# A hybrid attention block on one core: products of the RWKV preparation regrouped beside the input units, and channel sums taken from a rounded part and a rest

## The edit

- The two low-rank products (decay, `a`) of a pair move into one step, step 1, with the two row halves of the array alternating; the norm sum moves to step 0.
- The norm sum and the bonus sum become products in float32r: their operand is split into a rounded part and a rest (`ksq_hi`/`ksq_lo`, `rk_hi`/`rk_lo`), and each half of the columns takes two matmuls.
- `ksq_hi` is a second Square on ScalarE, `rk_hi` a copy on VectorE, both rests are subtractions on GpSimd, at the begin and the end of its work on a pair.
- The pieces on the other engines move with their inputs: Square to step 3 of the pair before, the sigmoids to step 1, the exponentials to step 2, the running sum to step 1, the maximum and the reciprocal to step 0, and VectorE's sequence from `kkn` to `rkp` from step 2 to step 3.

The diff, without the allocation of the new semaphore and an address:

```diff
@@ -95,10 +95,10 @@
-PREP_PE = ["decay", "aaa", "norm"]
-PREP_ACT = ["sig", "ksq", "aaa", "inc", "inv", "exc", "rnorm"]
-PREP_DVE = ["csum", "max", "recip", "kkn", "a", "bneg", "b", "k_a", "kmod", "rk"]
-PREP_POOL = ["csum_x", "kk", "chunk", "r", "k"]
+PREP_PE = ["norm", "lora"]
+PREP_ACT = ["ksq", "ksq_hi", "sig", "aaa", "inc", "inv", "exc", "rnorm"]
+PREP_DVE = ["max", "recip", "csum", "kkn", "a", "bneg", "b", "k_a", "kmod", "rk", "rk_hi"]
+PREP_POOL = ["ksq_lo", "kk", "csum_x", "chunk", "r", "k", "rk_lo"]
...
@@ -341,6 +342,16 @@
+        blk_r = sb("blk_r", [P, P], F32R)
+        prep_end = cursor[0]
+        cursor[0] = ffn_at
+        ksq_lo = sb("k_sq_lo", [P, T], F32R)
+        rk_hi = sb("rk_hi", [P, T], F32R)
+        rk_lo = sb("rk_lo", [P, T], F32R)
+        assert cursor[0] <= kv_at
+        cursor[0] = vtok_at
+        ksq_hi = sb("k_sq_hi", [P, T], F32R)
+        cursor[0] = prep_end
...
@@ -664,23 +676,33 @@
             for t in (ar[:, 0], ar[:, 1], bt, kt, vv):
                 g.memset(t[:, :, 0:PAD], 0.0).then_inc(edge, 1)
             for p in range(PAIRS):
+                pool.wait_ge(prep_act, after(PREP_ACT, p, "ksq_hi"))
+                if p:
+                    pool.wait_ge(prep_pe, after(PREP_PE, p - 1, "norm"))
+                g.tensor_sub(ksq_lo[:], ksq[:], ksq_hi[:].bitcast(F32)).then_inc(prep_pool, 1)
+                pool.wait_ge(shifted, 2 + 3 * p + 2)
+                if p:
+                    pool.wait_ge(prep_dve, after(PREP_DVE, p - 1, "bneg"))
+                g.tensor_scalar(kkn[:], kp[p % 2][:], vcol[:, V_KK + p:V_KK + p + 1], None,
+                                ALU.mult).then_inc(prep_pool, 1)
                 pool.wait_ge(prep_dve, after(PREP_DVE, p, "csum"))
                 if p:
                     pool.wait_ge(prep_act, after(PREP_ACT, p - 1, "exc"))
-                    pool.wait_ge(prep_dve, after(PREP_DVE, p - 1, "bneg"))
                 g.tensor_sub(csum_x[:], csum[:], sig_w[:]).then_inc(prep_pool, 1)
-                pool.wait_ge(shifted, 2 + 3 * p + 2)
-                g.tensor_scalar(kkn[:], kp[p % 2][:], vcol[:, V_KK + p:V_KK + p + 1], None,
-                                ALU.mult).then_inc(prep_pool, 1)
                 pool.wait_ge(prep_act, after(PREP_ACT, p, "inc"))
                 g.tensor_copy(pc[:, p, :], p_inc[:, C - 1 - PAD::C]).then_inc(prep_pool, 1)
                 g.tensor_tensor(ar[:, 1, p, PAD:TP], rp[p % 2][:], p_inc[:], ALU.mult).then_inc(prep_pool, 1)
                 pool.wait_ge(prep_dve, after(PREP_DVE, p, "kmod"))
                 pool.wait_ge(prep_act, after(PREP_ACT, p, "inv"))
                 g.tensor_tensor(kt[:, p, PAD:TP], kmod[:], p_inv[:], ALU.mult).then_inc(prep_pool, 1)
+                pool.wait_ge(prep_dve, after(PREP_DVE, p, "rk_hi"))
+                if p:
+                    pool.wait_ge(bonus_pe, p)
+                g.tensor_sub(rk_lo[:], rkp[:], rk_hi[:].bitcast(F32)).then_inc(prep_pool, 1)
 
             pool.wait_ge(prep_pool, PAIRS * len(PREP_POOL))
             pool.wait_ge(bonus_dve, PAIRS)
+            pool.wait_ge(bonus_pe, PAIRS)
             pool.wait_ge(prep_act, after(PREP_ACT, PAIRS - 1, "rnorm"))
             pool.wait_ge(v_tp, PAIRS)
             g.memset(s_st[:], 0.0).then_inc(mix_zero, 1)
...
@@ -810,19 +832,22 @@
                     s_.activation(sg[:], sg[:], ACT.Sigmoid).then_inc(lora_act, 1)
                     act.wait_ge(vec_ok, 2)
                 q, step = divmod(u - 5, 4)
-                if q in range(PAIRS) and step == 0:
-                    act.wait_ge(prep_pe, after(PREP_PE, q, "decay"))
+                if q + 1 in range(PAIRS) and step == 3:
+                    act.wait_ge(shifted, 2 + 3 * (q + 1) + 2)
+                    if q >= 0:
+                        act.wait_ge(prep_dve, after(PREP_DVE, q, "recip"))
+                    for t in (ksq, ksq_hi):
+                        s_.activation(t[:], kp[(q + 1) % 2][:], ACT.Square,
+                                      scale=vcol[:, V_KK + q + 1:V_KK + q + 2]).then_inc(prep_act, 1)
+                if q in range(PAIRS) and step == 1:
+                    act.wait_ge(prep_pe, after(PREP_PE, q, "lora"))
                     if q:
                         act.wait_ge(prep_dve, after(PREP_DVE, q - 1, "k_a"))
                     s_.activation(halves(sig_w[:]), both(4), ACT.Sigmoid,
                                   bias=vcol[:, V_DB + q:V_DB + q + 1]).then_inc(prep_act, 1)
-                    act.wait_ge(shifted, 2 + 3 * q + 2)
-                    s_.activation(ksq[:], kp[q % 2][:], ACT.Square,
-                                  scale=vcol[:, V_KK + q:V_KK + q + 1]).then_inc(prep_act, 1)
-                if q in range(PAIRS) and step == 1:
-                    act.wait_ge(prep_pe, after(PREP_PE, q, "aaa"))
                     s_.activation(halves(a_gate[:]), both(6), ACT.Sigmoid,
                                   bias=vcol[:, V_AB + q:V_AB + q + 1]).then_inc(prep_act, 1)
+                if q in range(PAIRS) and step == 2:
                     if q:
                         act.wait_ge(prep_pool, after(PREP_POOL, q - 1, "k"))
                     act.wait_ge(prep_dve, after(PREP_DVE, q, "csum"))
...
@@ -830,7 +855,6 @@
                     s_.activation(p_inv[:], csum[:], ACT.Exp, scale=DEC).then_inc(prep_act, 1)
                     act.wait_ge(prep_pool, after(PREP_POOL, q, "csum_x"))
                     s_.activation(p_exc[:], csum_x[:], ACT.Exp, scale=-DEC).then_inc(prep_act, 1)
-                if q in range(PAIRS) and step == 2:
                     act.wait_ge(prep_dve, after(PREP_DVE, q, "recip"))
                     s_.activation(rnorm[:], rnorm[:], ACT.Sqrt).then_inc(prep_act, 1)
                 if 19 <= u < 23:
...
@@ -1081,6 +1105,7 @@
                              ALU.mult, ALU.add).then_inc(vec_ok, 1)
             dve.wait_ge(vec_ok, 2)
             dve.wait_ge(edge, 9)
+            v_.tensor_copy(blk_r[:], blk).then_inc(blk_ok, 1)
 
             n_shift = 0
             for u, (kind, f, p) in enumerate(ORDER):
...
@@ -1101,23 +1126,23 @@
                     n_shift += 1
                 lo_unit(dve, u + 2)
                 q, step = divmod(u - 5, 4)
+                if q - 1 in range(PAIRS) and step == 0:
+                    dve.wait_ge(bonus_pe, q)
+
+                    m = HALF - META
+                    v_.tensor_mul(bonus[:, q - 1, 0:m], psum[:, 6, META:HALF], vv[:, q - 1, C:C + m])
+                    v_.tensor_mul(bonus[:, q - 1, m:SEQ], psum[:, 7, 0:HALF], vv[:, q - 1, C + m:TP]).then_inc(bonus_dve, 1)
                 if q in range(PAIRS) and step == 0:
+                    dve.wait_ge(prep_pe, after(PREP_PE, q, "norm"))
+                    v_.tensor_scalar(halves(ksq[:]), both(4), 1e-24, None, ALU.max).then_inc(prep_dve, 1)
+                    dve.wait_ge(prep_dve, after(PREP_DVE, q, "max"))
+                    v_.reciprocal(rnorm[:], ksq[:]).then_inc(prep_dve, 1)
+                if q in range(PAIRS) and step == 1:
                     dve.wait_ge(prep_act, after(PREP_ACT, q, "sig"))
                     if q:
                         dve.wait_ge(prep_act, after(PREP_ACT, q - 1, "exc"))
                     v_.tensor_tensor_scan(csum[:], reset, sig_w[:], 0.0, ALU.mult, ALU.add).then_inc(prep_dve, 1)
-                if q - 1 in range(PAIRS) and step == 0:
-                    dve.wait_ge(bonus_pe, q)
-
-                    m = HALF - META
-                    v_.tensor_mul(bonus[:, q - 1, 0:m], psum[:, 6, META:HALF], vv[:, q - 1, C:C + m])
-                    v_.tensor_mul(bonus[:, q - 1, m:SEQ], psum[:, 7, 0:HALF], vv[:, q - 1, C + m:TP]).then_inc(bonus_dve, 1)
-                if q in range(PAIRS) and step == 1:
-                    dve.wait_ge(prep_pe, after(PREP_PE, q, "norm"))
-                    v_.tensor_scalar(halves(ksq[:]), both(4), 1e-24, None, ALU.max).then_inc(prep_dve, 1)
-                    dve.wait_ge(prep_dve, after(PREP_DVE, q, "max"))
-                    v_.reciprocal(rnorm[:], ksq[:]).then_inc(prep_dve, 1)
-                if q in range(PAIRS) and step == 2:
+                if q in range(PAIRS) and step == 3:
                     dve.wait_ge(prep_pool, after(PREP_POOL, q, "kk"))
                     dve.wait_ge(prep_act, after(PREP_ACT, q, "rnorm"))
                     v_.tensor_mul(kkn[:], kkn[:], rnorm[:]).then_inc(prep_dve, 1)
...
@@ -1129,6 +1154,7 @@
                     if q:
                         dve.wait_ge(prep_pool, after(PREP_POOL, q - 1, "k"))
                         dve.wait_ge(bonus_pe, q)
+                        dve.wait_ge(prep_pool, after(PREP_POOL, q - 1, "rk_lo"))
                     v_.tensor_scalar(kmod[:], a_gate[:], vcol[:, V_KA + q:V_KA + q + 1],
                                      vcol[:, NVEC + q:NVEC + q + 1], ALU.mult, ALU.add).then_inc(prep_dve, 1)
                     dve.wait_ge(prep_dve, after(PREP_DVE, q, "k_a"))
...
@@ -1136,6 +1162,8 @@
                     dve.wait_ge(prep_dve, after(PREP_DVE, q, "kmod"))
```

(70 more changed lines are left out.)

## What the kernel has to compute

```python
w_log = -jax.nn.softplus(-(decay_base + jnp.tanh(xw) @ decay_up)) - 0.5
decay = jnp.exp(-jnp.exp(w_log.astype(f32)))
a = jax.nn.sigmoid(aaa_base + xa @ aaa_up)
...
kk = heads(k * k_k)
kk = kk / jnp.maximum(jnp.sqrt(jnp.sum(kk * kk, axis=-1, keepdims=True)), 1e-12)
k = k * (1.0 + (a - 1.0) * k_a)
...
bonus = jnp.sum(rh * kh * r_k.astype(f32), axis=-1, keepdims=True) * vh
```

## The kernel as it stood

| | |
|---|---|
| median of 3 runs | 918.1 us (917.25 to 918.97) |
| profiled execution: its own time, its span | 915.49 us, 913.7 us |
| PE busy | 881.7 us, 96% of the span |
| PEld (weight loads) busy | 729.6 us, 80% |
| DVE busy | 470.4 us, 51% |
| ACT busy | 410.1 us, 45% |
| POOL busy | 65.6 us, 7% |
| chain that ended last, by engine | PE 91%, DVE 3%, ACT 2% |
| mean granted TensorE clock | 0.995 |

### Its profile

One profiled execution on the slowest core, in us unless ns is written; L12 is line 12 of the kernel. 1 busy time (PEld: TensorE's weight loads), 2 busy tenths in 40 slices (PEclk: granted clock), 3 DMA queues, 4 the chain that ended last, 5 costly groups with the idle time before them and its releaser, 6 DMA issues.

```text
span 913.7 us, 19005 instructions
## 1 busy us (share of the span) xinstructions
PE 881.7 (96%) x8257; PEld 729.6 (80%) x8257; DVE 470.4 (51%) x634; ACT 410.1 (45%) x572; POOL 65.6 (7%) x84
## 2 busy tenths in 40 slices
PE   4899999999999999999999999999999999999997
PEld 3899999876877788776787887888888888888886
DVE  5348767436676745636566554444444444422243
ACT  5335554449878765664354432233333222221231
POOL 1011212011010101022200000000000000000000
PEclk9999999999999999999999999999999999999999
DMA  9231223321111112131276512333333332232221
GB/s 286 81 93 56 84 70 93 115 72 37 37 38 38 38 50 60 38 127 47 69 215 210 174 47 85 99 92 92 92 92 92 92 92 92 93 115 93 93 93 69
DMA packets 109150, 83.34 MB, mean 91 GB/s; under 512 B 2910, under 2 KB 99464, under 8 KB 108824
## 3 DMA queue, kind: packets, MB, share of 16 engines
q1 hardware_dynamic: 109080, 82.29, 29.6%
HBM read 76.51 MB, written 5.77 MB: 90 GB/s over the span
## 4 chain that ended last, share of the span: by engine, by line
PE 91%; DVE 3%; ACT 2%; issue 1%; DMA 1%; SPq 0%; POOL 0%; POOLq 0%; DVEq 0%; ACTq 0%
PE psum L554 48%; PE psum L1747 17%; PE psum L1498 9%; PE psum L1535 6%; PE psum L1672 2%; PE psum L1403 1%; PE psum L1682 1%; PE psum L1790 1%; PE psum L1653 1%; PE psum L1701 1%; DMA w_raw<-in_w_in 1%; ACT w_hi L539 1%; DVE w_lo L544 1%; PE psum L1394 1%; PE psum L1464 0%
## 5 line engine op out<-in xcount | busy, mean ns | idle before, releaser
L554 PE MATMUL psum<-h_hi,w_hi 128*128 128x512 f32 (+1 forms) x736 | 233.6, 353 | 6.8 <-DVE w_lo L544 5.1
L554 PE MATMUL psum<-h_lo,w_hi 128*128 128x512 f32 (+1 forms) x736 | 231.1, 349 | 0.0
L554 PE MATMUL psum<-h_hi,w_lo 128*128 128x512 f32 (+1 forms) x736 | 229.9, 348 | 0.0
L554 PEld LDWEIGHTS psum<-h_hi,w_hi 128*128 128x128 f32 x736 | 129.3, 189 | 28.2 <-DVE w_lo L544 5.7
L544 DVE TENSOR_TENSOR w_lo<-w_raw,w_hi 128x1024 fp32r<-128x1024 f32 x69 | 85.4, 1238 | 127.1 <-ACT w_hi L539 127.1
L554 PEld LDWEIGHTS psum<-h_lo,w_hi 128*128 128x128 f32 x736 | 128.7, 189 | 18.8 <-issue 1.0
L554 PEld LDWEIGHTS psum<-h_hi,w_lo 128*128 128x128 f32 x736 | 129.0, 190 | 18.0
L1349 DVE TENSOR_TENSOR w_lo<-w_raw,w_hi 128x1024 fp32r<-128x1024 f32 x44 | 53.8, 1225 | 132.6 <-ACT w_hi L1026 132.6
L539 ACT ACTIVATE w_hi<-w_raw 128x1024 fp32r<-128x1024 f32 x70 | 73.8, 1055 | 79.4 <-PE psum L1747 63.0
L1026 ACT ACTIVATE w_hi<-w_raw 128x1024 fp32r<-128x1024 f32 x44 | 46.3, 1056 | 69.8 <-PE psum L554 69.8
L1747 PE MATMUL psum<-w_hi,act_hi 128*128 128x512 f32 x144 | 45.7, 389 | 0.0
(11 more groups left out here) (293 smaller groups left out, 1497.2 us busy)
## 6 DMA issues: line engine op xcount, KB each, us to landing
w_raw<-in_w_in SPq DMA_DIRECT2D x42, 512.0 KB, 3.9
w_raw<-in_w_g SPq DMA_DIRECT2D x22, 512.0 KB, 3.7
w_raw<-in_w_u SPq DMA_DIRECT2D x22, 512.0 KB, 3.7
w_raw<-in_w_d SPq DMA_DIRECT2D x22, 512.0 KB, 3.5
w_raw<-in_w_out SPq DMA_DIRECT2D x8, 512.0 KB, 5.5
kept_gates<-gate_raw SPq DMA_DIRECT2D x10, 256.0 KB, 2.7
sig_t<-kept_gates SPq DMA_DIRECT2D x10, 256.0 KB, 3.0
x_in<-in_x SPq DMA_DIRECT2D x4, 512.0 KB, 6.4
```

Source lines behind the costliest of these rows:

```text
L554: mm = nc.tensor.matmul(o, w[:, (w0 + i) * P:(w0 + i + 1) * P], xs[:, k, c0:c1], start=(n == 0), stop=(n == total - 1))
```

## Expected

TensorE was taken to set the end, so its waits are paid in full: 24.8 us waits + 6.8 clock - 9 saving = 22.6 us, a little less taken because the clock need not fall each time: 938 us, range 929 to 946.

## Timing with the edit

The kernel now needs 2.9% more time.

The changed kernel takes 943.93 us (943.07 to 945.84 in 4 runs), the kernel before 918.4 us beside it: a ratio of 1.0288, 95% interval 1.0268 to 1.0308. Forecast were 938 us, 929 to 946.

The account below looks back on a forecast made before the run.

Parts of the forecast that it names:

- The waits: TensorE before the bonus sum: about 5.6 us in each of four pairs, 24.8 us together with the norm sum's further waits.
- the sequence: VectorE's long sequence, moved one unit later behind the value unit: 9.6 us from the eviction to the end of rk_prod.
- a copy: New rounding copy after rk_prod, ahead of the bonus sum: some 0.6 us, an estimate.
- a subtraction on GpSimd: The rest of the bonus operand, computed on GpSimd after the copy: 1.32 us, as for k_t.
- the next unit: TensorE's unit of 48 split products, 0.24 us for two: TensorE arrives at the bonus sum after about 5.9 us.
- a further wait for the norm's operand: Norm sum in three pairs waits for its own rest, queued on GpSimd behind the other: 1.3 less 0.5 us each.
- The clock: Granted clock probably falls after each wait, as to 0.79 over 8 us earlier: 1.7 us lost, four times, 6.8 us.
- The saving: TensorE's small products: split channel sums and overlapping low-rank products save 2.2 us a pair, 9 us in all.
- The other side: VectorE and GpSimd finish inside the 5.9 us unit, only the saving stays: 909 us; faster by over 0.2% given 0.06.

## Looking back

### Why the prediction was right, and what it sized too small

**The cause.** The kernel is slower because the bonus sum stayed where it was while the chain that makes its operand became later by more than the time there was to spare. VectorE's long sequence moved one unit later, and the split put a copy and a subtraction behind it. TensorE, which sets the end, then stands still in each of the four pairs: 25.3 us in the trace, all on the rest that GpSimd computes last. With the bonus fed from data that lie ready, and the rest of the squared key queued earlier, the same order and the same added work took 911.8 us against 917.5 us before: the waits and what they bring are the whole loss. Two more runs divide what makes the operand late. With VectorE's sequence alone put back by one unit the kernel took 930.75 us. With the bonus alone back in float32, so that TensorE waits for one copy and one subtraction less, it took 931.2 us. Each takes off about half. The split itself, in the old order, was not slower at all: 915.3 us, ratio 0.9974. So the moves alone cost some 14 us, and the split of the bonus sum costs some 13 us more only on top of them, when nothing is left to spare.

With the sequence put back, it still starts 6.7 us after the eviction of the k unit, behind ScalarE's exponentials and root, which moved too. In the kernel before it started 3.6 us after that eviction (at 104.97):

```profile
108.59 0.71 DVE L1123 TENSOR_TENSOR kk_n<-kk_n,r_norm 128x528 f32<-128x528 f32 x1 [0.32 <-ACT r_norm L835]
```

The remedy that this points to, the bonus sum moved one unit later too, was not tried.

**The waits.** The prediction added the sequence (9.6 us from the eviction), a copy (0.6, an estimate for which it gives no row) and a subtraction on GpSimd (1.32), took off the next unit (5.9), and had 5.6 us for each wait and 24.8 us with a further wait for the norm's operand. The trace has 9.2, 0.43 and 2.21 us, TensorE is ready some 5.1 us after the eviction, and the waits are 6.9 us in three pairs and 4.6 in the last, 25.3 us in all. The sum held, its parts less so: three waits were forecast 1.3 us too short, the last 1 us too long, and the 2.4 us set down for the norm did not show. That the total came out within 0.5 us is in part luck. The subtraction was too small in the sum: it ran beside VectorE's `w_lo` and took 2.21 us, while the like one for the squared key took 1.31 us. The further wait hardly came up, since the bonus sum ran at the low clock and took up most of it.

**The clock.** It was put at 6.8 us, from a stretch near the start where an idle TensorE was followed by a clock of 0.79 over 8 us. After the new waits two matmuls took 0.44 us for some 6 us, in place of 0.245. The stretch that counts runs from the last two matmuls of the unit before the first wait to the next stage's first product with `x_inv`; its ends are here in the kernel before (first two rows) and in the changed kernel (the tile's rows give first and last start):

```profile
88.44 0.41 PE L554 MATMUL psum<-h_hi,w_lo 128*128 128x264 f32 x2
L1498 PE MATMUL psum<-x_inv,aab x720: 218/218/267, 203.4 to 384.8; 64*64 64x64 f32 x180
89.06 0.40 PE L566 MATMUL psum<-h_hi,w_lo 128*128 128x264 f32 x2
L1530 PE MATMUL psum<-x_inv,aab x720: 218/218/268, 233.3 to 415.4; 64*64 64x64 f32 x180
```

The changed kernel needs 144.2 us and the kernel before 115.0 us. The run without the waits needs 113.4 us with 4.1 us of a wait of its own, which makes the products' saving in that stretch 5.7 us. Of the 29.2 us more, 25.3 are the waits; with the saving taken back, 29.2 - 25.3 + 5.7 = 9.6 us remain for the low clock and short gaps. Filling the waits with other matmuls kept the clock up and shortened the stretch by 7.1 us. That run still had to fill some 0.7 us in front of each of three norm sums, a wait which in the changed kernel the slow bonus sum covers; this is most of the difference between 7.1 and 9.6. So the term was between about right and 3 us too small, as one counts those waits. That the whole kernel with the waits filled then took 942.7 us, hardly less than 943.9, is only partly explained (3.6 us more idle time in the next stage, without a releaser), and stays open.

The Trainium skill, "TensorE: Matmul & The Clock Gate", "What's actually happening", has two levels, 1.2 and 2.4 GHz, set by how busy the array has been. The trace agrees: 0.50 in the window after the first wait, 1.00 in the next.

**The saving.** It was put at 9 us. By the traces the run without the waits is 913.7 - 909.6 = 4.1 us shorter than before and has 4.1 us of a new wait in it: 8.2 us. By the medians it is 5.7 us shorter, which makes 9.8 us. The 9 us held. The two low-rank products, on separate row halves of the array, do overlap: eight matmuls in 1.09 us, where four took 1.08 us.

**The other side.** As the strongest way to a faster kernel, at 909 us, the prediction named that VectorE and GpSimd finish within the next unit. They missed it by 6.7 us. The run without the waits shows that the price named for that case was near: 911.8 us.

**What remains to the measured time.** 938 us were forecast and 943.9 us measured. The sum of the prediction was 22.6 us, and some 2.6 us of it were taken off because the clock might not fall each time; it did fall after each of the four waits. The terms as the traces have them, 25.3 us of waits and 9.6 us for the clock and short gaps, less 8.2 us of saving, make 26.7 us, against 25.5 us between the medians. The other 3 us over the sum are thus mainly the clock and the norm's waits under it, with 0.5 us of the bonus sum's waits; single traces do not divide them more finely.

### What to carry to other kernels

Where one engine is the bottleneck and others feed it in program order, count for each product on it the time from the release of its chain to its last operand, and compare with the work placed between; moving the chain by one place without its consumer costs what the move exceeds the time to spare, each time round, and work added to the chain then costs its full length. A saving on the bottleneck's own work is worth its microseconds only while every operand still arrives early, and a faster bottleneck arrives earlier. A wait is dearer than it looks where the clock falls behind it: about 6.3 us of idle time per pair here brought some 2 us more by the traces, which the whole time of the run with filled waits does not bear out.

### What the runs showed of the hardware

- VectorE and GpSimd held each other up. A scalar_tensor_tensor of 528 columns took 0.70 us alone (`b_neg`) and 1.90 to 1.96 us for `rk_prod` in every kernel, where `k_t` started on GpSimd some 0.05 us behind it. The subtraction on GpSimd took 1.31 us alone (the one for the squared key) and 2.21 us beside VectorE's `w_lo`. The Trainium skill, "SBUF — State Buffer", "SBUF: two separate sides", says that a VectorE instruction with two inputs in SBUF and a GpSimd instruction that reads SBUF share a port pair, which the one that starts first holds for its whole instruction while the other waits. The trace agrees in the size: `rk_prod` became longer by 1.2 us beside a `k_t` of 1.30 us, and the subtraction by 0.9 us behind a `w_lo` that had 1.06 us left. It does not agree in the order for the first pair: `rk_prod` has the earlier start in the profile, and `k_t` took its usual time.
- In the run whose waits were filled with other matmuls up to the last 1 to 2 us the clock fell once after idle stretches of only 0.93 and 0.62 us close together, and held after like ones (0.93 and 0.60, 0.94 and 0.61) in two other pairs of the same execution.
- The same stretch between 36 and 44 us, which the change does not touch, ran at a granted clock of 0.79 in the profiled execution before and 0.57 in the one after, with 48 matmuls against 28; 20 matmuls at 0.122 us are some 2.4 us (an estimate). That is one reason why the spans of those two lie 30.3 us apart and the medians 25.5.
